# Six of eight squared chunks summed by VectorE ahead of a norm's averaging product, and expert sums moved within a pass

### What is the reference?

```python
# first block, for each of 4 layers (mixer: MLA, stick-breaking, retention, MLA)
h = modulate(rms_norm(x, norm_g[i, 0]), sh_a, sc_a)
y = mixer(h)
x = x + g_a[:, None, :] * rms_norm(y, norm_g[i, 1])
h = modulate(rms_norm(x, norm_g[i, 2]), sh_f, sc_f)
y = jnp.square(jax.nn.relu(h @ ffn_w1[i])) @ ffn_w2[i]
x = x + g_f[:, None, :] * rms_norm(y, norm_g[i, 3])
# rms_norm: x * rsqrt(mean(x * x, axis=-1) + EPS) * g

# second block, moe_ffn: each expert on the tokens routed to it (8 of 64 experts a token)
a = jax.nn.silu(xb @ w_gate[e]) * (xb @ w_up[e])
return a @ w_down[e]
...
routed = jnp.zeros((n_tok + 1, d), h.dtype).at[slot_tok].add(y)[:n_tok]
shared = (jax.nn.silu(h @ s_gate) * (h @ s_up)) @ s_down
```

### What does the change do?

It has three parts. VectorE adds up the squares of the first six chunks with three additions, and TensorE makes one averaging product of their sum and one for each of the last two chunks. To place these additions in the second turn only, VectorE's loop over the two turns is written out. In the second expert layer both halves of the adding products of pass k-1 move to stand ahead of the gate and up products of pass k+1; the two down halves of a pass then follow each other. Three semaphores for loads and stores are merged into one, with their counts added up.

```diff
             def mean_square(n):
                 ph = PLAN["norm", n]
                 out, full = bank(ph, 0)
-                for i, k in enumerate((0, 2, 1, 3)):
-                    if i == 3 and n == 1:
-                        mod_columns(PLAN["mod_out", 0], 3, ("mla", 0), 5, 0)
-                    if k % 2:
-                        pe.wait_ge(sq_act, 8 * (n // 2) + 6 + k // 2 + 1)
-                    else:
-                        pe.wait_ge(sq_dve, 4 * (n // 2) + 2 + k // 2 + 1)
-                    for c in (2 * k, 2 * k + 1):
-                        m = mm(out[:, 0:T], ones_d, SQ[:, c, :], start=(i == 0 and c == 2 * k), stop=(i == 3 and c == 2 * k + 1))
+                pe.wait_ge(sq_summed, n // 2 + 1)
+                mm(out[:, 0:T], ones_d, SQ[:, 0, :], start=True, stop=False)
+                if n == 1:
+                    mod_columns(PLAN["mod_out", 0], 3, ("mla", 0), 5, 0)
+                pe.wait_ge(sq_act, 8 * (n // 2) + 8)
+                for c in (6, 7):
+                    m = mm(out[:, 0:T], ones_d, SQ[:, c, :], start=False, stop=(c == 7))
                 m.then_inc(full, 1)
...
                     for k in range(len(rounds)):
                         hidden_turned(k)
                         rows_turned(k + 2, 0)
+                        summed_rows(k - 1, 0)
+                        summed_rows(k - 1, 1)
                         gate_up(k + 1)
                         slots(k + 4)
                         rows_turned(k + 2, 1)
                         down(k, 0)
-                        summed_rows(k - 1, 0)
                         down(k, 1)
-                        summed_rows(k - 1, 1)
...
+                def six_summed():
+
+                    dve.wait_ge(sq_dve, 4 * s + 4)
+                    link(tt(SQ[:, 0:2, :], SQ[:, 0:2, :], SQ[:, 4:6, :], ADD))
+                    dve.wait_ge(sq_act, 8 * s + 7)
+                    link(tt(SQ[:, 0:2, :], SQ[:, 0:2, :], SQ[:, 2:4, :], ADD))
+                    tt(SQ[:, 0, :], SQ[:, 0, :], SQ[:, 1, :], ADD).then_inc(sq_summed, 1)
                 if s == 0:
...
                     mod_pair(4)
                     one(2, slice(4, 6), 0)
+                    six_summed()
                     mod_block(PLAN["mod_out", 0], 1, ("mla", 0), 3, 0)
...
                 elif ph.turns == 1:
                     for k in (0, 2):
                         one(k, slice(2 * k, 2 * k + 2), 0)
+                    six_summed()
                 else:
                     l = s // 2
-                    with dve.Fori(0, ph.turns) as turn:
+                    for turn in range(ph.turns):
                         for k in range(2):
                             for i, half in down_pieces(l, k):
                                 mod_piece(("down", l), i, half, turn)
                             if k == 0:
-                                one(0, bass.ds(turn * 4, 2), turn)
+                                one(0, slice(turn * 4, turn * 4 + 2), turn)
+                                if turn:
+                                    six_summed()
                             for i in down_jobs(l, k):
                                 mod_reduced(("down", l), i, turn)
```

More of the change, by code:

```diff
@@ L408, in build @@
         conds_loaded = sem("conds_loaded")
-        x_loaded = sem("x_loaded")
-        ctx_loaded = sem("ctx_loaded")
+        x_moved = sem("x_moved")
         zeros_set = sem("zeros_set")
@@ L426, in build @@
         sq_act = sem("sq_act")
+        sq_summed = sem("sq_summed")
         h_raw = sem("h_raw")
@@ L487, in build @@
             "silu", "gated", "hidden_t", "h_t", "output", "scaled", "added")}
-        stored = sem("stored")
         def wait_filled(eng, ph, k, turn=0):
@@ L711, in _ @@
                 if n == 3:
-                    sp.dma_start(X[:, :, 0:T], x_d).then_inc(x_loaded, 16)
+                    sp.dma_start(X[:, :, 0:T], x_d).then_inc(x_moved, 16)
             for s in range(SLOTS):
@@ L719, in _ @@
                 mods(("mla", 0), n // 2, n % 2)
-            sp.dma_start(X[:, :, T:TC], ctx_d).then_inc(ctx_loaded, 16)
+            sp.dma_start(X[:, :, T:TC], ctx_d).then_inc(x_moved, 16)
             def fixed(p):
@@ L762, in _ @@
                 sp.wait_ge(ln_ready, 3 * DC + chunks.stop)
-                sp.dma_start(out_d[:, chunks, :], X[:, chunks, 0:T]).then_inc(stored, 16)
-            sp.wait_ge(stored, 32)
+                sp.dma_start(out_d[:, chunks, :], X[:, chunks, 0:T]).then_inc(x_moved, 16)
+            sp.wait_ge(x_moved, 64)
             for s in range(SLOTS):
@@ L1705, in pre_norm @@
                 for c in range(DC):
-                    act.wait_ge(*((x_added, 8 * (s - 1) + c + 1) if s else (x_loaded, 16)))
+                    act.wait_ge(*((x_added, 8 * (s - 1) + c + 1) if s else (x_moved, 16)))
                     fn(H[:, c, 0:T], X[:, c, 0:T], ACT.Copy, scale=gains[:, l, 2 * (s % 2), c:c + 1]).then_inc(h_raw, 1)
@@ L2169, in pre_norm @@
                 for c in (6, 7):
-                    dve.wait_ge(*((x_added, 8 * (s - 1) + c + 1) if s else (x_loaded, 16)))
+                    dve.wait_ge(*((x_added, 8 * (s - 1) + c + 1) if s else (x_moved, 16)))
                     tt(SQ[:, c, :], X[:, c, 0:T], X[:, c, 0:T], MUL).then_inc(sq_dve, 1)
@@ L2871, in modulate_context @@
                 if n == 0:
-                    pool.wait_ge(ctx_loaded, 16)
+                    pool.wait_ge(x_moved, 32)
                 for c in range(DC):
```

### What did one profiled run look like?

How to read it: one execution, slowest core, us unless ns; L and a number is a source line. 1 busy time by engine, 2 the same in 40 slices (tenths; PEclk the granted TensorE clock), 3 DMA queues, 4 the chain that set the end, 5 groups by cost and what they waited for, 6 DMA issues and landing times.

```text
span 3328.8 us, 39012 instructions
## 1 busy us (share of the span) xinstructions
PE 3141.5 (94%) x13998; PEld 2117.7 (64%) x13998; DVE 1326.4 (40%) x3030; ACT 546.2 (16%) x1148; POOL 401.0 (12%) x462
## 2 busy tenths in 40 slices
PE   7998999999999999999999989998999998899897
PEld 5887878888888887888574434444436675333333
DVE  4777634675014675677352422222212043111112
ACT  3300122001121004100141111111112022111111
POOL 0000120001010000000121122211213001010000
PEclk9999999999999999999999999999999999999999
DMA  8687625874436872576200899999985207999996
GB/s 313 259 339 291 258 102 202 316 291 151 152 126 229 316 290 88 221 261 251 75 13 29 315 363 375 374 383 365 364 318 203 80 34 291 413 407 415 393 412 258
DMA packets 135328, 860.24 MB, mean 258 GB/s; under 512 B 20592, under 2 KB 24048, under 8 KB 37744
## 3 DMA queue, kind: packets, MB, share of 16 engines
q1 hardware_dynamic: 94000, 664.84, 51.0%
q0 software_dynamic: 40288, 191.41, 16.6%
q10 hardware_dynamic: 864, 1.67, 0.1%
HBM read 845.77 MB, written 35.13 MB: 265 GB/s over the span
## 4 chain that ended last, share of the span: by engine, by line
PE 79%; DMA 13%; DVE 4%; issue 1%; ACT 1%; SPq 1%; POOL 0%; POOLq 0%; ACTq 0%; DVEq 0%
PE ps L791 15%; PE ps L1201 13%; PE ps L1485 11%; DMA ring<-stream_in 10%; PE ps L1186 10%; PE ps L900 8%; PE ps L1509 7%; PE ps L1527 3%; DMA arena<-mod_stream_in 2%; PE ps L1446 2%; PE ps L858 1%; DVE arena L2051 1%; PE ps L867 1%; PE ps L1300 1%; PE ps L870 1%
## 5 line engine op out<-in xcount | busy, mean ns | idle before, releaser
L1485 PE MATMUL ps<-ring,arena 128*64 128x512 f32 (+2 forms) x2112 | 559.3, 627 | 78.5 <-DMA ring<-stream_in 76.9
L1201 PE MATMUL ps<-arena,ring 128*128 128x256 f32 x2048 | 446.1, 381 | 13.6 <-DVE arena L2398 13.6
L1485 PEld LDWEIGHTS ps<-ring,arena 128*64 128x64 f32 (+2 forms) x2112 | 201.0, 150 | 382.8 <-issue 376.6
L2051 DVE SCALAR_TENSOR_TENSOR arena<-arena,cond 128x512 f32<-128x512 f32 x602 | 425.8, 748 | 41.1 <-DMA arena<-mod_stream_in 32.0
L1201 PEld LDWEIGHTS ps<-arena,ring 128*128 128x128 f32 x2048 | 391.0, 191 | 68.7 <-issue 15.2
L1186 PE MATMUL ps<-H,ring 128*128 128x256 f32 x1920 | 415.1, 379 | 0.0
L1186 PEld LDWEIGHTS ps<-H,ring 128*128 128x128 f32 x1920 | 365.0, 190 | 49.4
L1509 PE MATMUL ps<-ring,arena 128*64 128x512 f32 (+2 forms) x1056 | 284.4, 603 | 21.4 <-DMA ring<-stream_in 11.3
L1678 ACT ACTIVATE arena<-ps 128x512 f32<-128x512 f32 (+2 forms) x331 | 167.3, 506 | 720.3 <-PE ps L791 280.4
L2598 DVE TENSOR_TENSOR arena<-arena,ps 128x256 f32<-128x256 f32 x76 | 32.0, 421 | 581.0 <-ACT arena L1937 581.0
L1509 PEld LDWEIGHTS ps<-ring,arena 128*64 128x64 f32 (+2 forms) x1056 | 94.4, 145 | 183.8 <-issue 168.4
(11 more groups left out here) (293 smaller groups left out, 3123.1 us busy)
## 6 DMA issues: line engine op xcount, KB each, us to landing
ring<-stream_in SPq DMA_DIRECT2D x611, 1024.0 KB, 9.4
arena<-mod_stream_in POOLq DMA_DIRECT2D x130, 1024.0 KB, 5.7
arena<-mod_stream_in SPq DMA_DIRECT2D x8, 1024.0 KB, 13.3
YS<-mod_stream_in SPq DMA_DIRECT2D x6, 1024.0 KB, 5.6
moe_out<-zeros POOLq DMA_DIRECT2D x18, 256.0 KB, 7.8
arena<-stream_in SPq DMA_DIRECT2D x4, 1024.0 KB, 5.8
stat<-stream_in SPq DMA_DIRECT2D x2, 1024.0 KB, 5.0
moe_in<-YS POOLq DMA_DIRECT2D x1, 2048.0 KB, 7.1
```

What stands on the lines that cost most here:

```text
L1201: m = mm(out[:, i * T:(i + 1) * T], w[:, c * P:(c + 1) * P], f_h[:, 16 * half + c, :], start=(half == c == 0), stop=(half == 1 and c == 15))
L1485: m = mm(out[at, :], e_xt[:, k % 2, 4 * part + c, at], w[:, c * TC:(c + 1) * TC], start=(part == c == 0), stop=(part == 1 and c == 3))
L2051: ins = stt(acc, w, x, acc, MUL, ADD)
```

### How long did it take before?

| | before |
|---|---|
| median of 3 runs | 3331.35 us |
| the profiled execution's own time | 3330.53 us |
| its span in the trace | 3328.8 us |
| PE busy | 3141.5 us (94%) |
| DVE busy | 1326.4 us (40%) |
| ACT busy | 546.2 us (16%) |
| chain that ended last | PE 79%, DMA 13%, DVE 4% |
| matmuls of gate and up (L1485), both expert layers | 559.3 us busy, 78.5 us idle before, of it 76.9 us for the weights |
| the same line from 2860 us on: waits for the weights | 40.4 us in 9 waits |
| waits of ACT's root (L1686) for the averages of L884 | 19.4 us in 8 waits |

### What was expected?

TensorE was taken to bound the kernel, jointly with the weight stream in the second expert layer. Norms: 6 x 1.6 + 1.0 - 0.5 = 10 us less; expert layer: 3 us lost and 3 us gained cancel; 3321 us, range 3313 to 3332.

### Faster or slower?

About level: a run takes 0.19% more time than it did.

The change makes the kernel a little slower: 3339.68 us (median of 21 runs) against 3334.21 us before (21 runs beside them), a ratio of 1.0019 with a 95% interval of 1.001 to 1.0028. That is 3 to 9 us.

A forecast was written before the change was run, and what follows sets the result against it.

The forecast's parts named there:

- The bank wait: Second expert layer, between the down halves: TensorE waits for ScalarE's eviction, about 0.9 us in 28 passes, 25 us in all.
- Most of this replaces waits for weights, I take 3 us.: Second expert layer: most of the 25 us of bank waits replaces waits for weights; 3 us is lost.
- 3 us less behind the last weights, as two adding products fewer remain there.: End of the second expert layer: two sums fewer remain after the last weights, 2 x 1.98 - 0.9 = 3 us less.
- 1.6 us less for each mixer norm but the first.: Mixer norms but the first: fewer averaging products bring the root earlier, VectorE's sums stay hidden; 1.6 us less each.
- The first norm was to lose 0.5 us: First norm: VectorE's chain is the later one and TensorE's last transposes wait for it; about 0.5 us more.
- 1.6 us less for each feed-forward norm.: Norms after the feed-forward but the last: fewer averaging products bring the root earlier; 1.6 us less each.
- 1.0 us less for the last norm.: Last feed-forward norm: VectorE's reductions end just after TensorE's products, so it gains perhaps 1.0 us only.
- The other side: Second expert layer: the 25 us of bank waits are not absorbed and slow the weight stream, 3343 us; slower had chance 0.09.

### Why was the prediction wrong?

It forecast 3321 us, 10 us less from the norms and nothing from the expert layer. The kernel went from 3334.21 to 3339.68 us. The main cause is the expert layer: TensorE now waits 28 times for ScalarE to evict the first down half out of the bank that both halves share, 21.1 us in all (0.7 us before), and only 13.6 us of waits for weights went away in return. With the moved sums alone the layer took 562.4 us and not 555.6 us and the kernel 3337.53 us beside 3333.02 us; with the same order but 0.9 us of other products between the halves the waits fell to 2.7 us, the layer took 554.2 us and the kernel 3330.25 us. The second cause is that the norms, which were to pay for it, brought nothing together: with their part alone the kernel took 3334.97 us beside 3333.02 us. In the change's trace the eight norms come to 3.0 us more, in place of 10 us less (0.95 - 0.10 - 1.64 - 1.63 us for the mixers of the four layers, 1.5 + 2.1 + 2.0 - 0.15 us for their feed-forward parts).

**The bank wait.** It was foreseen that TensorE would wait for the eviction, and nearly rightly sized: 28 waits of 0.9 us, 25 us; measured 0.75 us each, 21.1 us. The Trainium skill, "Perfetto Trace Analysis", section "Matmuls", says that independent groups of products should go round the PSUM banks so that an eviction runs beside the next group's products. The traces agree: with both halves in one bank and nothing between them TensorE stands for 0.76 us.

**"Most of this replaces waits for weights, I take 3 us."** This is the first step that failed. The reason was a DMA share of about 1.00 and 6.7 us of idle TensorE in a stretch of 50. Waits for weights fell from 48.9 to 35.3 us, so 13.6 us of the 20.4 us of added waits were taken up and 6.8 us stayed. Where TensorE had waited for nothing there was nothing to replace: a stretch in which it had been busy for all 50.00 us has 47.73 us now. The first half of the last pass's down products, which waits for the last weights in both traces, began 542.4 us behind the LayerNorm's root and not 532.2 us (3308.33 - 2765.91, and 3296.43 - 2764.23): the stream ended 10.2 us later and not 3. The two adding products that the tail lost, 3.6 us, now stand ahead of that point, which the prediction did not count; they are not what held the stream up, since with 0.9 us of other products between the halves, and the adding products in the same place, the last down products began at 533.5 us. In two late stretches the stream ran at 358 and 384 GB/s where it had 381 and 416. That the ring's slots are given back later there, and the transfers then pause, is the reading of these rates; when each slot was given back was not followed.

**3 us less behind the last weights, as two adding products fewer remain there.** Right: from the last pass's first down half to the turning of the sums 8.2 us (3308.33 to 3316.55), before 11.0 us (3296.43 to 3307.44). So the layer came out at 10.2 - 2.8 = 7.4 us more, and not at zero.

**1.6 us less for each mixer norm but the first.** Right for what the norms themselves give. The stretches of layers 2 and 3 are 1.64 and 1.63 us shorter in the change and in each of the three kernels with the summed squares. In layer 1 the norm gives the same, but in two of the four traces TensorE's clock falls earlier in that stretch and takes 1.5 us back. The first norm was to lose 0.5 us, as TensorE was said to wait there for VectorE with its last transposes. Before the change it did not wait: they started at 137.01 with no idle time ahead of them, behind twelve averaging records. With the shorter average they wait 1.98 us. The change's trace is 0.95 us longer there, the three others from nothing to 1.9 us.

**1.6 us less for each feed-forward norm.** This is the second step that failed, and it failed in sign: layers 1 and 2 lost 2.0 us each (228.2 us and not 226.2 us for their feed-forward stretches), and layer 0 lost 1.5 us, counted from its first averaging record to the next first product. The prediction read VectorE's last reduction ending just behind TensorE's products, and counted it for the last norm alone. It looked at who delays the average and not at what stands behind it: the fold of the next layer's modulation rows needs that last reduction, and the sixteen average records had hidden it. VectorE's three additions took 1.8 us, 24 us ahead of the average, and a wait for modulation weights in between did not take them up: it was 2.47 us before and 2.56 us after, with another of 0.47 us behind it. So the reduction came late, the averages were shorter, and TensorE waited 2.0 us for the fold. With the additions left out of these norms and kept in the mixer norms, and the expert layer's order as before, the stretches were 226.2 and 226.1 us, and the kernel took 3330.16 us beside 3334.23 us.

**1.0 us less for the last norm.** Right at the norm, where the root came 1.5 us earlier, and lost again behind it: the part from the root ahead of layer 3's feed-forward to the second block's first root took 285.16 us beside 285.31 us. Behind the norm 32 product records took 8.85 us and not 7.48 us, at a granted clock of 0.73 and not 1.00. The summed squares of this norm are not the cause: the kernel that has them in the mixer norms alone takes 1.3 us more there too (286.59 us). All four kernels with summed squares somewhere have it, and the three without do not; what it hangs on was not tried.

**The clock, which the prediction did not have.** Six to seven tenths of the loss of the feed-forward norms of layers 1 and 2 came from it. TensorE had been idle for 0.4 and then 2.0 us, the granted clock over the 6 us around the end of the second wait was 0.72, part of it at the lower level of 1.2 GHz, and the twelve filler records took 4.54 us in place of 2.86 us. As the fillers stand ahead of the next layer's first product in TensorE's order, they held it up: in layer 1 its input was ready at 773.20 us, and it started at 774.86 us. With four more filler products inside the wait, and the expert layer as before, the twelve records took 2.86 us again, the two stretches were 1.5 and 1.3 us shorter, and the kernel took 3330.98 us and not 3334.97 us by the medians. The Trainium skill, "TensorE: Matmul & The Clock Gate", section "What's actually happening", says that TensorE runs at 1.2 GHz after being idle and at 2.4 GHz after sustained work. The trace agrees, 0.72 with the wait and 1.00 without it.

**The other side.** The prediction had it as bank waits that slow the stream, with 3343 us. It was right in its mechanism. A third of the added waits came through (6.8 of 20.4 us), and of the 13 us that it set against them the tail gave its 3 and the norms nothing. That its 3343 us lies near the measured 3339.68 us is in part luck: 25 us of waits, of which 6.8 us came through, stood against 10 us from the norms that did not come.

The single ratios of the two parts, 1.001 with intervals from 0.9999, do not part from 1 by themselves. What supports them is that the same stretches differ in the same way in every trace that has the part; there is one trace of each kernel.

### What carries over to other kernels?

When work is taken off an engine, look at what it had been hiding: the next product in that engine's order, and the eviction between two writes to one bank. A wait can cost more than its length: here 2.0 us of it were followed by 1.5 us more, as the clock fell and slower filler products stood in the way, and four fillers inside the wait gave 1.3 to 1.5 us of this back. And a stream that is full on average took up only 13.6 of 20.4 us of added waits, as a wait can replace another only where the consumer is already waiting; count the waits for it stretch by stretch, and put any other ready work between two halves that share a bank.

### What was not expected of the hardware?

The same idle time does not always lower the clock. In layer 1's mixer TensorE stands idle for 1.4 us and again for 1.3 us in all seven traces. In the kernel before, the products behind run at full speed:

```profile
500.07 0.88 PE L1067 MATMUL ps<-arena,YS 128*128 128x384 f32 x2 [1.29 <-POOL arena L2844]
```

In the change's trace, as in that of the norms alone, they take nearly twice as long:

```profile
501.56 1.62 PE L1064 MATMUL ps<-arena,YS 128*128 128x384 f32 x2 [1.29 <-POOL arena L2852]
```

That is where layer 1's mixer norm lost its 1.6 us again. Behind the last norm of the first block it is the same: TensorE is idle for 2.26 us in both traces, and the products behind took 7.48 us before and 8.85 us after. What decides between the two was not tried. A stretch with the same code and the same waits can thus come out 1.3 to 1.5 us longer in one kernel than in another.
